# Four places for x and earlier decays in the state-space groups; first two output tiles of a stage taken together

**Profile.** The page is one execution under the profiler, slowest core; times in us unless marked ns, Lnnn a source line. Parts: engine busy times, 40 slices in busy tenths (PEclk is TensorE's granted clock), DMA queues, the critical chain, the costliest instruction groups (busy, mean ns, idle before and its releaser), DMA issues. The chain is left out here.

```text
span 3610.3 us, 44469 instructions
## 1 busy us (share of the span) xinstructions
PE 3267.8 (91%) x17672; PEld 2608.8 (72%) x17672; DVE 2137.9 (59%) x2499; ACT 1255.7 (35%) x1906; POOL 1368.4 (38%) x625
## 2 busy tenths in 40 slices
PE   7999998999898899988999988979988758789997
PEld 5778776888766678966888767657876546568885
DVE  6586775888755575344747474867964667531012
ACT  4333433323244323233323342333433444332222
POOL 3434453444332234334444343326631223234442
PEclk9999998999999999999999999989999979899998
DMA  3223353464332246353444233423234545422321
GB/s 116 88 88 126 117 189 113 161 246 154 120 115 82 93 134 167 112 176 134 136 156 139 63 121 100 144 79 125 98 111 128 158 143 172 129 76 85 108 85 67
DMA packets 237261, 447.05 MB, mean 124 GB/s; under 512 B 59792, under 2 KB 119888, under 8 KB 230272
## 3 DMA queue, kind: packets, MB, share of 16 engines
q1 hardware_dynamic: 229984, 433.73, 37.4%
q10 hardware_dynamic: 7072, 10.49, 0.8%
HBM read 394.78 MB, written 49.37 MB: 123 GB/s over the span
## 5 line engine op out<-in xcount | busy, mean ns | idle before, releaser
L356 POOL TENSOR_TENSOR third_feed_lo<-third_feed_raw,third_feed_hi 128x1024 fp32r<-128x1024 f32 (+3 forms) x191 | 449.7, 2357 | 811.9 <-ACT third_feed_hi L349 794.0
L356 POOL TENSOR_TENSOR second_feed_lo<-second_feed_raw,second_feed_hi 128x1024 fp32r<-128x1024 f32 (+3 forms) x182 | 405.6, 2230 | 667.0 <-ACT second_feed_hi L349 637.8
L356 POOL TENSOR_TENSOR first_feed_lo<-first_feed_raw,first_feed_hi 128x1024 fp32r<-128x1024 f32 (+4 forms) x182 | 398.8, 2195 | 563.3 <-ACT first_feed_hi L349 553.4
L273 PE MATMUL shared_ps<-third_h_hi,third_feed_hi 128*128 128x512 f32 (+1 forms) x776 | 324.6, 418 | 59.1 <-ACT lgate_rows_out L869 11.9
L275 PE MATMUL shared_ps<-third_h_hi,third_feed_lo 128*128 128x512 f32 (+1 forms) x776 | 312.6, 403 | 0.0
L274 PE MATMUL shared_ps<-third_h_lo,third_feed_hi 128*128 128x512 f32 (+1 forms) x776 | 312.5, 403 | 0.0
L349 ACT ACTIVATE third_feed_hi<-third_feed_raw 128x1024 fp32r<-128x1024 f32 (+3 forms) x191 | 190.7, 1001 | 288.3 <-PE ffn_low L275 79.1
L349 ACT ACTIVATE second_feed_hi<-second_feed_raw 128x1024 fp32r<-128x1024 f32 (+3 forms) x182 | 173.9, 956 | 210.8 <-PE ffn_low L275 70.8
L349 ACT ACTIVATE first_feed_hi<-first_feed_raw 128x1024 fp32r<-128x1024 f32 (+4 forms) x182 | 168.6, 929 | 212.2 <-PE mixer_acc L275 81.9
L273 PE MATMUL mixer_acc<-first_h_hi,first_feed_hi 128*128 128x512 f32 x544 | 222.6, 409 | 14.4 <-DVE first_h_lo L428 10.2
L273 PEld LDWEIGHTS shared_ps<-third_h_hi,third_feed_hi 128*128 128x128 f32 (+1 forms) x776 | 152.1, 196 | 107.5 <-issue 66.6
(11 more groups left out here) (763 smaller groups left out, 7995.2 us busy)
## 6 DMA issues: line engine op xcount, KB each, us to landing
third_feed_raw<-in_stream SPq DMA_DIRECT2D x156, 512.0 KB, 3.5
second_feed_raw<-in_stream SPq DMA_DIRECT2D x130, 512.0 KB, 3.5
first_feed_raw<-in_stream SPq DMA_DIRECT2D x120, 512.0 KB, 3.4
ffn_ada_w<-in_w_ada SPq DMA_DIRECT2D x48, 1024.0 KB, 5.3
shared_seg<-scratch_cum SPq DMA_DIRECT2D x32, 512.0 KB, 7.4
scratch_gates<-mixer_gate ACTq DMA_DIRECT2D x32, 256.0 KB, 2.1
mix_gin<-scratch_gates SPq DMA_DIRECT2D x32, 256.0 KB, 3.2
first_feed_raw<-in_stream SPq DMA_DIRECT2D x28, 256.0 KB, 3.0
```

What stands on the lines that cost most here:

```text
L273: nc.tensor.matmul(out, w_hi, x_hi, start=start, stop=False)
L356: eng.tensor_tensor(self.lo[:, p % self.cut, :n], self.raw[:, p % self.deep, :n], self.hi[:, p % self.cut, :n].bitcast(F32), ALU.subtract) ...
```

**Starting point.**

- median of 3 runs: 3604.33 us (3600.9 to 3611.52)
- the profiled execution, its own time: 3612.13 us
- its span: 3610.3 us
- granted TensorE clock, mean: 0.952
- TensorE (PE) busy: 3267.8 us (91%)
- VectorE (DVE) busy: 2137.9 us (59%)
- ScalarE (ACT) busy: 1255.7 us (35%)
- GpSimd (POOL) busy: 1368.4 us (38%)

**Reference program.**

```python
def _ssd_scan(x, bm, cm, a, s0):
    # x (B,L,G,E,P) scaled by dt; bm,cm (B,L,G,N); a (B,L,G,E) <= 0; s0 (B,G,E,N,P)
    def step(S, inp):
        xi, bi, ci, ai = inp
        cum = jnp.cumsum(ai, axis=1)
        seg = cum[:, :, None] - cum[:, None, :]
        Lm = jnp.exp(jnp.where(mask, seg, -jnp.inf))
        cb = jnp.einsum('btgn,bsgn->btsg', ci, bi)
        y = jnp.einsum('btsg,btsge,bsgep->btgep', cb, Lm, xi)
        y = y + jnp.einsum('btgn,bgenp->btgep', ci, S) * jnp.exp(cum)[..., None]
        S_new = jnp.exp(cum[:, -1])[..., None, None] * S + jnp.einsum(
            'bsgn,bsge,bsgep->bgenp', bi, jnp.exp(cum[:, -1:] - cum), xi)
        return S_new, y
...
    o_b = o_b + lp['d_skip'].reshape(SSM_GROUPS, SSM_HPG, 1) * xh
    o_b = o_b.reshape(Bn, L, SSM_INNER) * jax.nn.silu(z)
    o_b = rms_norm_3(...)          # a norm over each of the 4 groups
    y_b = o_b @ lp['w_pb']

def _swiglu(h, w_gate, w_up, w_down):
    return (jax.nn.silu(h @ w_gate) * (h @ w_up)) @ w_down
```

**Patch.** x tiles 2 and 3 get places of their own (in the buffer `xw`, which is free at that time), and are loaded one group ahead. ScalarE does the decays n = 2 and 3 of a group right after 0 and 1, ahead of the cutting of weights and of the squares and the root of the group before. Two loads of decays move ahead of loads of `e`. A new function `pair` takes the first two output tiles of a stage together, input by input; it is used in the feed-forward stages, in the first mixer, and in those row stages (`Rows`) that are given `ready` (three of them).

```diff
+def pair(pe, feed, pieces, ready, banks, x):
+    w = [feed.take(pe, *piece) for piece in pieces]
+    for c in range(DT):
+        pe.wait_ge(ready, c + 1)
+        for g in range(2):
+            last = product(feed.nc, banks[g], (w[g][0][:, c], w[g][1][:, c]), (x[0][:, c], x[1][:, c]), c == 0,
+                           c == DT - 1)
+            if c == DT - 1:
+                feed.spent(last)
...
 # stage_ffn
-                        for g in range(2):
+                        if f == 0:
+                            pair(pe, feed, ((up, 0), (up, 1)), norm.lesser, (acc[:, 0], acc[:, 1]), h)
+                        for g in range(2 if f else 0):
...
 # Rows.tensor
+        if self.at["pe"] == 0 and upto >= 2 and self.ready is not None:
+            names = [job[:2] for job in self.jobs[:2]]
+            cols = [self.core.piece_shapes[self.core.pieces.index(name)][1] for name in names]
+            pair(pe, self.feed, names, self.ready, [self.acc[:n, i, :self.toks] for i, n in enumerate(cols)], self.x)
+            self.turns("pe", 2)
...
 # first mixer
-            for j in range(8):
-                dense(j)
+            pair(pe, feed, ROWS1[:2], norm.lesser, (acc[:, 0], acc[:, 1]), h)
+            for j in range(1, 8):
+                if j >= 2:
+                    dense(j)
                 if j:
                     qk_sums(j - 1)
...
 # state-space stage
+        def x_place(j):
+            return x[:, j] if j < 2 else xw[:, j - 2]
...
 # SyncE
                 def load_x(g, j):
-                    n = 4 * g + j
-                    if n >= 2:
-                        sp.wait_ge(x_turned, n - 1)
-                    loads.load_x(sp, g, j)
+                    if g and j < 2:
+                        sp.wait_ge(x_turned, 4 * g + j - 3)
+                    elif g:
+                        sp.wait_ge(product_, 6 * g + j - 4)
+                    loads.load_x(sp, g, j, x_place(j))
...
-                    load_x(g, 2)
-                    load_x(g, 3)
                     if g:
                         for j in range(2, 4):
                             load_gate(g - 1, j)
+                    else:
+                        load_x(0, 2)
+                        load_x(0, 3)
...
                     dense.sync(sp, before(g, 1))
+                    if g < 3:
+                        load_x(g + 1, 2)
+                        load_x(g + 1, 3)
                     load_cum(g, 4)
+                    load_cum(g, 5)
                     load_e(g, 3)
-                    load_cum(g, 5)
                     load_e(g, 4)
                     load_cum(g, 6)
+                    load_cum(g, 7)
                     load_e(g, 5)
-                    load_cum(g, 7)
...
 # ScalarE
-                    decay(g, 0)
+                    for n in range(2):
+                        decay(g, n)
                     dense.scalar(act, before(g, 0))
-                    decay(g, 1)
+                    for n in range(2, 4):
+                        decay(g, n)
                     dense.scalar(act, pieces_by(g, 0, 0))
                     if g:
                         square(g - 1)
                     dense.scalar(act, pieces_by(g, 0, 1))
                     if g:
                         root(g - 1)
-                    decay(g, 2)
-                    decay(g, 3)
```

More of the change, by code:

```diff
@@ L603, in _ @@
                             for c in range(DT):
-                                if f == 0 and g == 0:
-                                    pe.wait_ge(norm.lesser, c + 1)
                                 last = product(nc, acc[:, 2 * (f % 2) + g], (w_hi[:, c], w_lo[:, c]),
@@ L1202, in dense @@
                 for c in range(DT):
-                    if d == 0:
-                        pe.wait_ge(norm.lesser, c + 1)
                     last = product(nc, acc[:, d % 2], (w_hi[:, c], w_lo[:, c]), (h[0][:, c], h[1][:, c]), c == 0,
@@ L3523, in _ @@
                     load_start(hd)
-                ssm.load_x(sp, 0, 0)
-                ssm.load_x(sp, 0, 1)
+                ssm.load_x(sp, 0, 0, ssm.x[:, 0])
+                ssm.load_x(sp, 0, 1, ssm.x[:, 1])
                 ssm.load_b(sp, 0)
@@ L3715, in __init__ @@
         self.e_in = [s.sem(f"e_in{n}") for n in range(3)]
-        self.x_in = [s.sem(f"x_in{n}") for n in range(2)]
+        self.x_in = [s.sem(f"x_in{n}") for n in range(4)]
         self.cum_in = [s.sem(f"cum_in{n}") for n in range(4)]
@@ L3720, in heads, with load_x @@
         return slice(32 * d + 8 * g, 32 * d + 8 * g + 8)
-    def load_x(self, sp, g, j):
+    def load_x(self, sp, g, j, to):
         at = P * (4 * g + j)
-        sp.dma_start(self.x[:, j % 2], self.dram["xbc"][at:at + P]).then_inc(self.x_in[j % 2], 16)
+        sp.dma_start(to, self.dram["xbc"][at:at + P]).then_inc(self.x_in[j], 16)
     def load_b(self, sp, g):
@@ L4070, in _ @@
                         n = 4 * g + j
-                        pe.wait_ge(x_in[j % 2], 16 * (n // 2 + 1))
+                        pe.wait_ge(x_in[j], 16 * (g + 1))
                         if j >= 2:
@@ L4077, in _ @@
                             at = slice(c * P, (c + 1) * P)
-                            last = nc.tensor.transpose(ps[:, 4 + j % 2, at], x[:, j % 2, at], core.ident[:])
+                            last = nc.tensor.transpose(ps[:, 4 + j % 2, at], x_place(j)[:, at], core.ident[:])
                         last.then_inc(x_turned, 1)
```

**Effect.** Run time stayed within half a per cent, down by 0.49%.

The changed kernel took 3587.81 us (median of 11 runs, 3579.48 to 3593.96) against 3604.33 us (now also of 11 runs, 3600.9 to 3611.52). Its ratio to the kernel before, from all these runs, is 0.9951, 95% interval [0.9943, 0.9959], which is 17.7 us of 3604.33. The time is inside the predicted range, 6 us above the predicted 3582.

What follows compares the result with a forecast made beforehand. TensorE (91% busy) was taken as the bound, so gains come from its waits: 5 + 7 + 2 + 6 + 1 + 3 = 24 us, cut to 22 for overlaps, giving 3582 us; range 3562 to 3599 in 8 of 10 cases.

Steps and rivals of the forecast that it cites:

- Bound by TensorE's waits: Whole program: TensorE is 91% busy and bounds it, so time can only come out of its waits.
- Pairs: First two tiles of stages: about 1 us gained in each of three feed-forward stages; mixer and row stages come out even.
- second assumption: Mixer and row stages: the third tile waits for a later eviction, mostly two instructions of 0.60 us, so these come out even.
- x: State-space groups: x loads a group ahead no longer end waits; 5 us in group 2, 7 us in 1 and 3.
- Early decays: State-space groups: two blocks of ScalarE work leave from behind the root; 2 us in group 2, 6 us in group 3.
- Moved loads of decays: Load order in the state-space groups: gives perhaps 1 us.
- The way to a slower kernel: Four groups: decays delay weight cutting, TensorE starves some 7 us in each, about 3618 us; slower by over 0.3%: 0.05.

Runs made afterwards that it cites:

- the state-space part alone: The changed kernel with the pairs taken out in all stages; ratio 0.9974 to the kernel before, 9.4 us less.

**Why the time came out as predicted, and the sum did not.**

The main cause: the gain of 17.7 us (ratio 0.9951) comes about half from the pairs of first tiles, which alone made the kernel 9.4 us faster (interval 5.4 to 13.3), and half from the state-space groups, which alone did the same (5.8 to 13.0). In the groups two loads of decays that moved ahead of loads of `e` gave 7.6 us alone (4.3 to 10.8), the places for x 6.1 us alone (2.9 to 9.4), the early decays nothing. The prediction of 3582 us (range 3562 to 3599) was 6 us off, but its terms were mis-sized in both directions.

**Bound by TensorE's waits: right in the main.** TensorE is 91% busy before and after, with the same 17672 matmuls. Of the 24.3 us between the two profiled spans 11.9 us are idle time of TensorE; the other 12.4 us are busy time as it is drawn, longer for matmuls behind a gap (0.50 instead of 0.39 us), and how much of it is drift between two executions was not measured.

**Pairs, predicted 3 us (1 in each feed-forward stage, nothing in the others): too small.** They gave 9.4 us. By the profiles with and without them the first two tiles took 1.4 to 2.2 us less in each feed-forward stage (5.2 in all), 0.8 less in the first mixer and 1.3 and 1.9 less in two row stages. The prediction took the 0.30 us that TensorE waits before a late input as the cost of that input. But with late inputs TensorE began a product every 1.26 us (33.09 and 34.35 in the first mixer), and without them every 0.68 us (33.04 to 33.72). A late input cost 0.58 us, twice the idle time in the trace: a busy matmul is drawn 0.39 us long while the next starts after 0.23, so part of a gap lies under the drawn length. The Trainium skill states in Perfetto Trace Analysis, Tensor Engine Instruction, that the end of a TensorE instruction is an estimate of the profiler; these rows agree, since lengths of 0.39 us overlap at a spacing of 0.23. Its second assumption, that evictions take the gain back in the mixer and in the row stages, failed too: these three stages gave 4.0 us, and the longest such wait that arose was 1.02 us, in one of them. In the first mixer the sums behind the first two tiles started 14.56 us after the first matmul before (26.85 to 41.41) and 12.58 us after the whole change (27.43 to 40.01).

**x, predicted 12 us (5 in group 2, 7 in groups 1 and 3): about half.** The places for x alone gave 6.1 us. The mechanism was seen, that z would be the next wait, but not how much it would keep: xg and z stayed in the same queue behind the loads of decays, of states and of `e` (the exponentials of the running sums), and in the changed kernel VectorE waited 8.03 us for z in group 2 where TensorE had waited 12.19 us for x. Not all of group 2's length after the change is z's: with the places for x alone it was 82.7 us against 85.1 before, and the early decays kept it at 89.1. With the z loads moved ahead of states and e as well, that wait was 1.02 us, group 2 went from 89.1 to 81.9 us, and the kernel was at 0.9929 of the time before.

**Early decays, predicted 8 us (2 in group 2, 6 in group 3): wrong.** Alone they changed the time by +0.08% (interval -0.02 to +0.18%), and with them put back the changed kernel was not slower (0.9936). The step that failed: the longest mask wait, 8.1 us in group 3, was put down to ScalarE being late with decays 2 and 3. It was the mask of decay block 5, and that block's load went out 6.4 us after block 4's, since a load of `e` that waits for VectorE stood between them in SyncE's program: SyncE issued nothing from 3068.49 to that load at 3073.26, and block 5 right behind it at 3074.54. The Trainium skill states in DMA: Bandwidth & Descriptors, Anatomy of one DMA — SWDGE (gpsimd) path, that a wait for a semaphore is done by the issuing sequencer ahead of the dispatch; the trace agrees, for loads of SyncE, with those 4.8 us. The early decays alone did shorten that mask wait, to 3.7 us, but TensorE then waited 4.3 instead of 1.9 us for the mask of block 4, and group 3 stayed as long (91.3 us against 91.6). The move had two prices that were not foreseen. The switch of function table behind the square root, 1.28 us, now falls on decay 4, which is on the path. The Trainium skill's ScalarE: Activation LUTs, Table sets: the hidden batching unit, puts square root and exponential into different sets; the trace agrees, with one load of 1.28 us at each such change. And in group 2 a mask of GpSimd now runs beside the instruction of VectorE that TensorE waits for, which took 1.99 us instead of 0.75. With the decays put back in the changed kernel group 2 was 83.0 instead of 89.1 us; neither price was tried by itself, and the two do not make up the whole.

**Moved loads of decays, predicted 1 us: by far too small.** Alone they gave 7.6 us, the largest part in the groups, and taking them out of the changed kernel cost 5.8 us (the two intervals overlap a little). TensorE's waits for masks of GpSimd, 23.3 us in all before, were 13.2 us with them alone. The prediction had this term, but put it at 1 us without a reason and gave the wait that it shortens to the early decays.

**The way to a slower kernel, four decays in a row that keep weights from being cut in each group, to 3618 us: did not happen.** In the profile after the change TensorE has no wait for weights in the four groups. That the sum held is luck: two terms too small (pairs and loads, short by 6.4 and 6.6 us) stood against two too large (decays and x, over by about 8 or more and by 6 us).

**What to carry to other kernels.**

Follow a wait back to its load's issue before giving it to a part of a change: the engine named in the longest mask wait here was only the last of a chain that started in the load queue. Then ask whether the time fell, and not only the wait: the early decays halved that wait and gained nothing. Where one queue issues all loads in program order, moving one load forward hands its wait to the next load in line, so move all that a step needs. The cost of late inputs is read from the spacing of the matmuls' starts with and without them, not from the idle time beside them.

**What the runs showed of the hardware.**

The time that SyncE takes to issue a load does not follow from its size. In the changed kernel four blocks of decays of 512 KB each took it 0.43, 0.58, 3.79 and 1.45 us, one after the other (6.38 us from 2910.44), and four loads of 256 KB behind them, of xg and z, 0.60, 0.43, 0.43 and 1.48 us. So 13.7 us passed between the first of those blocks (2910.44) and the first load of xg and z behind them (2924.11). Part of that may be waiting that the profile doesn't show.

VectorE's instruction for the skip with xg (128x512, the first of the gate step) took 0.75 us where no mask of GpSimd ran. Where one was running as it started, it took 1.99 us in the changed kernel, 2.83 us in the state-space part alone and 1.95 us with the z loads earlier, and each time it ended 0.54 to 0.55 us behind the end of the mask. That it was held up by the mask is read from this coincidence; no run tried it by itself.
